# Stick-breaking attention: groups of two heads in a ring of four in place of groups of four heads in a ring of two

## The diff under test

A group has two heads, and `zs` and `sp` hold four groups, which is the same memory. TensorE makes the scores of group s in step s, its sums in step s+2 and its values in step s+4; VectorE scales in step s, adds and masks in step s+1 and subtracts in step s+2; ScalarE takes Abs, Exp, Ln in step s and the last Exp in step s+3. The order of TensorE's and ScalarE's work inside a step stays; VectorE now makes `sp` of the last group before it subtracts from the one before.

```diff
-SB_GROUP = 4
+SB_GROUP, SB_RING = 2, 4
+SB_STEPS = SB_HEADS // SB_GROUP
...
-            ("zs", [P, 2 * SB_GROUP, BLK], F32), ("sp", [P, 2 * SB_GROUP, BLK], F32)])
+            ("zs", [P, SB_RING * SB_GROUP, BLK], F32), ("sp", [P, SB_RING * SB_GROUP, BLK], F32)])
... TensorE
-            for step in range(SB_HEADS // SB_GROUP + 2):
-                for stage, lag in ((sb_values, 2), (sb_scores, 0), (sb_later, 1)):
-                    if 0 <= step - lag < SB_HEADS // SB_GROUP:
+            for step in range(SB_STEPS + 4):
+                for stage, lag in ((sb_values, 4), (sb_scores, 0), (sb_later, 2)):
+                    if 0 <= step - lag < SB_STEPS:
... ScalarE
+            for step in range(SB_STEPS + 3):
+                if step < SB_STEPS:
+                    g = sb_slots(step)
                     act.wait_ge(sb_read, (step + 1) * SB_GROUP)
-                    if step >= 2:
-                        act.wait_ge(later_done, (step - 1) * SB_GROUP)
+                    if step >= SB_RING:
+                        act.wait_ge(later_done, (step - SB_RING + 1) * SB_GROUP)
                     me.link(f(sp[:, g, :], zs[:, g, :], ACT.Abs))
                     me.link(f(sp[:, g, :], sp[:, g, :], ACT.Exp, scale=-1.0))
                     f(sp[:, g, :], sp[:, g, :], ACT.Ln, bias=1.0).then_inc(soft_abs, 1)
-                if step >= 1:
-                    g = slice(((step - 1) % 2) * SB_GROUP, ((step - 1) % 2 + 1) * SB_GROUP)
-                    act.wait_ge(logit_ready, step)
+                if step >= 3:
+                    g = sb_slots(step - 3)
+                    act.wait_ge(logit_ready, step - 2)
                     f(zs[:, g, :], zs[:, g, :], ACT.Exp).then_inc(share_ready, 1)
... VectorE
+            for step in range(SB_STEPS + 2):
+                if step < SB_STEPS:
+                    if step >= SB_RING:
+                        dve.wait_ge(sb_pv, (step - SB_RING + 1) * SB_GROUP)
                     for h in range(step * SB_GROUP, (step + 1) * SB_GROUP):
                         dve.wait_ge(sb_scored, h + 1)
...
+                if 1 <= step <= SB_STEPS:
+                    g = sb_slots(step - 1)
+                    dve.wait_ge(sb_read, step * SB_GROUP)
+                    dve.wait_ge(soft_abs, step)
                     me.link(stt(out=sp[:, g, :], in0=zs[:, g, :], scalar=0.0, in1=sp[:, g, :], op0=ALU.max, op1=ALU.add))
                     tt(sp[:, g, 0:P], sp[:, g, 0:P], keep_g, ALU.mult)
                     tt(sp[:, g, T:BLK], sp[:, g, T:BLK], keep_g, ALU.mult).then_inc(soft_ready, 1)
+                if step >= 2:
+                    for h in range((step - 2) * SB_GROUP, (step - 1) * SB_GROUP):
...
+                    dve.wait_ge(later_read, (step - 1) * SB_GROUP)
+                    g = sb_slots(step - 2)
+                    tt(zs[:, g, 0:P], zs[:, g, 0:P], drop_g, ALU.add)
+                    tt(zs[:, g, T:BLK], zs[:, g, T:BLK], drop_g, ALU.add).then_inc(logit_ready, 1)
```

More of the change, by code:

```diff
@@ L905, in sb_later @@
                     pe.wait_ge(later_read, h - 1)
-                b, l = 2 + h % 2, sp[:, h % (2 * SB_GROUP), :]
+                b, l = 2 + h % 2, sp[:, h % (SB_RING * SB_GROUP), :]
                 mm(PS[:, b, 0:T], tri_after[:, :], l[:, 0:T], True, False)
@@ L915, in sb_values @@
                 b, c0 = 4 + kt // 2, (kt % 2) * T
-                v, share = v1[:, :, h * HD:(h + 1) * HD], zs[:, h % (2 * SB_GROUP), :]
+                v, share = v1[:, :, h * HD:(h + 1) * HD], zs[:, h % (SB_RING * SB_GROUP), :]
                 mm(PS[r, b, c0:c0 + T], v[:, 0, :], share[:, 0:T], True, False)
                 mm(PS[r, b, c0 + P:c0 + T], v[:, 1, :], share[:, T:BLK], False, True).then_inc(sb_pv, 1)
-            for step in range(SB_HEADS // SB_GROUP + 2):
-                for stage, lag in ((sb_values, 2), (sb_scores, 0), (sb_later, 1)):
-                    if 0 <= step - lag < SB_HEADS // SB_GROUP:
+            for step in range(SB_STEPS + 4):
+                for stage, lag in ((sb_values, 4), (sb_scores, 0), (sb_later, 2)):
+                    if 0 <= step - lag < SB_STEPS:
                         for h in range((step - lag) * SB_GROUP, (step - lag + 1) * SB_GROUP):
@@ L1223, in _, with sb_slots @@
             me.barrier()
-            for step in range(SB_HEADS // SB_GROUP + 1):
-                if step < SB_HEADS // SB_GROUP:
-                    g = slice((step % 2) * SB_GROUP, (step % 2 + 1) * SB_GROUP)
+            def sb_slots(group):
+                return slice((group % SB_RING) * SB_GROUP, (group % SB_RING + 1) * SB_GROUP)
+            for step in range(SB_STEPS + 3):
+                if step < SB_STEPS:
+                    g = sb_slots(step)
                     act.wait_ge(sb_read, (step + 1) * SB_GROUP)
-                    if step >= 2:
-                        act.wait_ge(later_done, (step - 1) * SB_GROUP)
+                    if step >= SB_RING:
+                        act.wait_ge(later_done, (step - SB_RING + 1) * SB_GROUP)
                     me.link(f(sp[:, g, :], zs[:, g, :], ACT.Abs))
@@ L1727, in _, with sb_slots @@
             drop_g = drop_t[:, :].unsqueeze(1).broadcast_to([P, SB_GROUP, P])
[L1728 to L1731, removed]
+            def sb_slots(group):
+                return slice((group % SB_RING) * SB_GROUP, (group % SB_RING + 1) * SB_GROUP)
+            for step in range(SB_STEPS + 2):
+                if step < SB_STEPS:
+                    if step >= SB_RING:
+                        dve.wait_ge(sb_pv, (step - SB_RING + 1) * SB_GROUP)
                     for h in range(step * SB_GROUP, (step + 1) * SB_GROUP):
                         dve.wait_ge(sb_scored, h + 1)
[L1734 to L1747, removed]
+                        ts(zs[:, h % (SB_RING * SB_GROUP), :], PS[:, h % 2, 0:BLK], HD ** -0.5, None, ALU.mult).then_inc(sb_read, 1)
+                if 1 <= step <= SB_STEPS:
+                    g = sb_slots(step - 1)
+                    dve.wait_ge(sb_read, step * SB_GROUP)
+                    dve.wait_ge(soft_abs, step)
                     me.link(stt(out=sp[:, g, :], in0=zs[:, g, :], scalar=0.0, in1=sp[:, g, :], op0=ALU.max, op1=ALU.add))
@@ L1750, in _ @@
                     tt(sp[:, g, T:BLK], sp[:, g, T:BLK], keep_g, ALU.mult).then_inc(soft_ready, 1)
+                if step >= 2:
+                    for h in range((step - 2) * SB_GROUP, (step - 1) * SB_GROUP):
+                        z = zs[:, h % (SB_RING * SB_GROUP), :]
+                        dve.wait_ge(later_done, h + 1)
+                        tt(z, z, PS[:, 2 + h % 2, 0:BLK], ALU.subtract).then_inc(later_read, 1)
+                    dve.wait_ge(later_read, (step - 1) * SB_GROUP)
+                    g = sb_slots(step - 2)
+                    tt(zs[:, g, 0:P], zs[:, g, 0:P], drop_g, ALU.add)
+                    tt(zs[:, g, T:BLK], zs[:, g, T:BLK], drop_g, ALU.add).then_inc(logit_ready, 1)
             split_banks(KT, 4)
```

## The program it belongs to

```python
SEQ, N_HEADS, HEAD_DIM, BLOCK_Q = 256, 16, 64, 128

def stick_breaking_attention(x, w_qkv, w_o):
    qkv = jnp.einsum("bsd,de->bse", x, w_qkv).reshape(b, s, 3, N_HEADS, HEAD_DIM)
    ...
    for blk in range(s // BLOCK_Q):
        ...
        z = jnp.einsum("bhqd,bhkd->bhqk", qb, kb) * scale
        causal = s_idx < t_idx
        log_keep = jnp.where(causal, jax.nn.log_sigmoid(-z), 0.0)
        later = lax.cumsum(log_keep, axis=3, reverse=True) - log_keep
        a = jnp.where(causal, jnp.exp(jax.nn.log_sigmoid(z) + later), 0.0)
        outs.append(jnp.einsum("bhqk,bhkd->bhqd", a, vb))
    ...
    return jnp.einsum("bse,ed->bsd", o, w_o)
```

## Baseline

| | us |
|---|---|
| time, median of 3 runs | 2494.86 (2494.44 to 2496.07) |
| the profiled execution | 2494.01, its span 2492.3 |
| the attention, first score matmul to the last of the values | 753.89 to 826.93 |
| 752 to 827, busy: PE, DVE, ACT | 43.19, 35.65, 35.33 |
| 752 to 827, granted TensorE clock | 0.72 |
| ScalarE table loads in the attention | 9 of 1.28 |
| one head's scores scaled from PSUM to `zs` on VectorE (128x384) | 0.55 |
| one group of four on VectorE: the addition in `sp`, each mask | 1.76, 0.69 |

### Its profile

How to read it: one execution, slowest core, us unless ns; L and a number is a source line. 1 busy time by engine, 2 the same in 40 slices (tenths; PEclk the granted TensorE clock), 3 DMA queues, 4 the chain that set the end, 5 groups by cost and what they waited for, 6 DMA issues and landing times.

```text
span 2492.3 us, 30658 instructions
## 1 busy us (share of the span) xinstructions
PE 2032.0 (82%) x11898; PEld 1485.1 (60%) x11898; DVE 884.2 (35%) x1824; ACT 724.4 (29%) x1158; POOL 81.0 (3%) x99
## 2 busy tenths in 40 slices
PE   6769888888696679888887569877999869778997
PEld 6755444444394544444443468675897868577896
DVE  4941111111344321111111555544444456434443
ACT  4320100101245211001001345333544445334452
POOL 1900000000000000000000000000000000000000
PEclk9979999999797779999998789788999989788998
DMA  7157999999840559999998432242455423223551
GB/s 258 35 205 297 422 422 422 422 422 421 336 162 26 188 205 421 422 422 422 422 422 348 119 127 91 69 129 76 155 176 158 132 92 111 84 68 114 173 183 54
DMA packets 146941, 575.32 MB, mean 231 GB/s; under 512 B 12578, under 2 KB 24764, under 8 KB 97692
## 3 DMA queue, kind: packets, MB, share of 16 engines
q1 hardware_dynamic: 144636, 566.72, 59.6%
q0 software_dynamic: 2208, 7.28, 1.0%
HBM read 572.91 MB, written 1.05 MB: 230 GB/s over the span
## 4 chain that ended last, share of the span: by engine, by line
PE 59%; DMA 18%; DVE 10%; ACT 5%; SPq 4%; issue 2%; DVEq 0%; ACTq 0%; POOL 0%; PEldq 0%; PEld 0%; POOLq 0%
PE PS L626 56%; DMA raw_more<-in_expert_w_up_dram 11%; DMA raw<-in_expert_w_up_dram 6%; SPq L495 4%; DVE gb L1508 1%; DVE w_lo L1410 1%; PE PS L700 1%; DVE al L1432 1%; ACT PS L1094 1%; ACT L1094 1%; ACT sp L1094 1%; PE PS L1017 1%; ACT ah L1094 0%; PE PS L953 0%; DVE x L1468 0%
## 5 line engine op out<-in xcount | busy, mean ns | idle before, releaser
L1410 DVE TENSOR_TENSOR w_lo<-raw,w_hi 128x1024 fp32r<-128x1024 f32 (+3 forms) x324 | 379.8, 1179 | 422.6 <-ACT w_hi L1089 419.7
L1089 ACT ACTIVATE w_hi<-raw 128x1024 fp32r<-128x1024 f32 (+3 forms) x324 | 326.0, 1015 | 396.8 <-PE PS L626 376.3
L626 PE MATMUL PS<-ah,w_hi 128*128 128x256 f32 x1216 | 354.2, 291 | 15.9 <-DVEq L398 8.3
L626 PE MATMUL PS<-al,w_hi 128*128 128x256 f32 x1216 | 351.4, 289 | 0.0
L626 PE MATMUL PS<-ah,w_lo 128*128 128x256 f32 x1216 | 351.1, 289 | 0.0
L626 PEld LDWEIGHTS PS<-ah,w_hi 128*128 128x128 f32 x1216 | 241.0, 198 | 18.4 <-DVE al L1432 9.0
L626 PEld LDWEIGHTS PS<-al,w_hi 128*128 128x128 f32 x1216 | 240.9, 198 | 0.1
L626 PEld LDWEIGHTS PS<-ah,w_lo 128*128 128x128 f32 x1216 | 240.5, 198 | 0.0
L626 PE MATMUL PS<-raw_more,xe 128*32 128x512 f32 x1024 | 137.1, 642 | 51.7 <-DMA raw_more<-in_expert_w_up_dram 51.7
L626 PE MATMUL PS<-w_hi,ah 128*128 128x512 f32 (+4 forms) x408 | 159.8, 392 | 22.3 <-DVEq L398 13.9
L626 PE MATMUL PS<-raw,xe 128*32 128x512 f32 x1024 | 140.3, 660 | 45.4 <-DMA raw<-in_expert_w_up_dram 43.7
(11 more groups left out here) (312 smaller groups left out, 2519.7 us busy)
## 6 DMA issues: line engine op xcount, KB each, us to landing
raw<-in_expert_w_up_dram SPq DMA_DIRECT2D x128, 1024.0 KB, 25.9
raw_more<-in_expert_w_up_dram SPq DMA_DIRECT2D x128, 1024.0 KB, 26.2
raw<-in_expert_w_down_dram SPq DMA_DIRECT2D x64, 1024.0 KB, 23.2
raw_more<-in_expert_w_down_dram SPq DMA_DIRECT2D x64, 1024.0 KB, 22.9
raw<-in_mlp_w_dram SPq DMA_DIRECT2D x128, 512.0 KB, 3.9
raw<-in_cross_wkv_dram SPq DMA_DIRECT2D x32, 512.0 KB, 4.0
raw<-in_odd_w_qkv_dram SPq DMA_DIRECT2D x24, 512.0 KB, 8.4
raw<-in_even_w_in_dram SPq DMA_DIRECT2D x20, 512.0 KB, 9.4
```

What stands on the lines that cost most here:

```text
L626: return pe.matmul(outp, lhsT, rhs, start=start, stop=stop, skip_group_check=True)
L1089: act.activation(tile_view(w_hi, d % CNV, d), tile_view(raw, slots[n], d), ACT.Copy).then_inc(hi_ready, 1)
L1410: dve.tensor_tensor(tile_view(w_lo, d % CNV, d), tile_view(raw, slots[n], d), tile_view(w_hi, d % CNV, d), ALU.subtract).then_inc(lo_ready, 1)
```

## A guess before measuring

The prediction took the attention as bound by a loop through ScalarE, TensorE and VectorE, not one engine. Its sum ended at 831 against 826.9, 4 us more, taken as 2.6 for some short trips: 2497.5 us, range 2491 to 2503.

## Measured

About level: a run takes 0.19% more time than it did.

The changed kernel takes 2501.16 us (median of 20 runs, 2494.84 to 2503.55), the kernel before in the same sessions 2496.01 us (20 runs, 2490.69 to 2499.87). The ratio is 1.0019, 95% interval 1.0013 to 1.0026: about 4.7 us slower. The page of the profiled execution (2503.32 us) gives

A forecast was written before the change was run, and what follows sets the result against it.

The forecast's parts named there:

- the slow clock: TensorE's slower pace after some 5 us of idleness, held likelier in steps 4 to 7; hand-overs then take 4.3 us.
- The added loads: ScalarE's table loads of 1.28 us in the attention rise from 9 to 17, adding 10 us.
- the loop through all engines: Attention's bound: ScalarE's last Exp, TensorE's values and new scores, VectorE's scaling into the same slot, then the next Abs.
- The trip: From ScalarE's last Exp through TensorE and VectorE to the next Abs: four waits, steps 4 to 7, 4.3 us each.
- some short trips: Some waits in steps 4 to 7 would be short, so 2.6 us more was taken in place of 4.
- the plain sum: ScalarE's attention timeline added up at the slower pace: it ends at 831 against 826.9, 4 us more.
- the tail: End of the attention after step 7: sums of two groups, subtractions, Exp and values, about 11 us.
- The way to the other side: Shorter bursts keep TensorE's clock up, trips take 3 us or less and overlap more of the tail: 2492 us.
- the fast pace: TensorE at its faster pace throughout the attention: trips about 3.0 us, end near 825, 2 us less than before.
- The small terms: In the attention: 768-column activations about 0.85 us each, ScalarE starts 1.6 us earlier, steps 0 to 3 end at 778.8.

## Review

### Why the prediction was near, and where it missed

**The main cause.** The change halves the group that ScalarE works at, and ScalarE must change its function table twice for each group. In the profile it loads 17 tables in place of 9, each 1.28 us, and all of them lie on the chain. That is 10.3 us added, with 3.1 us for 32 activations of 0.84 us in place of 16 of 1.48 us; against it stand 6.0 us less of waiting, 1.6 us of earlier start and 0.9 us at the end. The attention went from 73.04 to 77.97 us. With the loads held at nine and all else of the change in place it took 64.11 us, and the program was faster than before (2484.4 against 2493.9 us, ratio 0.9963). For that, Exp stood in place of Ln in every second group, so that the values were not those of the reference. Of the 13.9 us that this took off the attention 10.3 are the loads; 4.1 came with a faster TensorE, and 0.8 went to a new wait (0.3 is not assigned). Taking away the waits or the slow clock alone also made the kernel faster than before, but both stood in the kernel before as well, and the eight loads did not.

**The added loads were booked rightly; what a load costs in the kernel before was not asked.** The forecast added 8 loads, 10 us, and the trace has 10.3. In the kernel before most loads stood in time in which ScalarE would have waited anyway: with Exp in place of Ln, so that 8 of its 9 loads went, its attention fell from 73.04 to only 70.16 us, since the last Exp of a group then waited for VectorE instead (1.77, 2.73 and 2.91 us). I had expected 9.5 us less. The same edit in the changed kernel, where 16 of 17 loads went, took 23.35 us off its attention. The two groupings have a different bound: in groups of four the loop through all engines, in groups of two ScalarE's own line plus four waits.

The Trainium skill, in "ScalarE: Activation LUTs", section "What ACT_TABLE_LOAD costs", gives about 1283 ns for the load, which the 1.28 us of each load here bears out. It adds a drain of about 1380 ns for every switch, 2.66 us in all. The trace differs: the next activation starts 0.01 us behind the load and the load 0.02 us behind the activation before it, so that here a switch costs 1.28 us. An estimate by the page's 2.66 us for each switch would have the eight add 21 us.

The same page, in "Table sets: the hidden batching unit", advises to batch activations by set. What fewer switches are worth here the kernel with nine loads in place of 17 shows: 13.9 us of its attention, 10.3 of them the loads themselves. The page also names a set that holds exp and ln together. In this program as built a load stands between every Exp and Ln; no run here shows the other set.

**The trip remains: right.** The forecast said that the scores of group k still wait for the Exp that is ScalarE's last work in step k-1, so that it waits in steps 4 to 7, 4.3 us each at the slow clock. The trace has four waits of 4.35 us, and steps of 10.38 us where 10.3 were forecast. With that Exp one step earlier, and 17 loads as before, the waits were gone: a step took 5.92 us, the attention 57.75 us, the program 2479.45 against 2495.23 us (ratio 0.9928). So the trips, 17.4 us, are the largest wait that the change left in place, though the change did not add to the waits: ScalarE waited 31.8 us between its activations in the kernel before, and 25.8 in this one.

**The clock: half right.** The forecast held the slow pace for likelier, but counted on some short trips and took 2.6 us in place of the 4 us that its own sum gave. That step failed: none was short. The granted clock was 0.50 to 0.53 in all four trips, each behind more than 5 us in which TensorE idled. The measured 4.93 us, and about 4.7 in the program, are what the plain sum said, with 0.9 us more in the tail (11.9 us from the end of the fifth group's last Exp, against 11). The forecast of 2497.5 us was 3.7 below the 2501.16 measured: 1.4 us by this step, 0.9 by the tail, and 1.2 because the kernel before took 2496.01 us in 20 runs and not the 2494.86 of the first three. The ratio of 1.0019 falls within the 0.2% that the forecast held likeliest, but at its edge. The way to the other side, shorter bursts that keep the clock up, did not happen by itself. With unused matmuls in the idle time it did: the granted clock was 1.00 in the trips, which took 2.94 us against the 3.0 forecast for this case, the attention took 69.40 us, 3.6 less than in the kernel before where the forecast had 2 less for the fast pace, and the program was faster than the kernel before (ratio 0.9976). The end near 825 us that the forecast gave for the fast pace leaves some 10 us for the tail; it took 8.9. But the slow clock is older than the change. Its mean over the attention rose, from 0.72 to 0.78, and the same treatment took 6.3 us from the attention of the kernel before, against 8.6 from the changed one. By these profiles 2.3 us of the loss could hang on the clock. By whole programs it could be more: the older kernel with unused matmuls gained only 1.5 us (ratio 0.9991, interval 0.9981 to 1.0001). How much of the loss is the clock's is not settled.

The Trainium skill, in "TensorE: Matmul & The Clock Gate", section "Part 1: The HAM clock gate", describes a gate that runs the array at 1.2 GHz when it has been idle and at 2.4 GHz when it is busy. The trips agree: 0.51 behind 5.19 us of idleness, 1.00 behind 1.26.

**The small terms** held. An activation of 768 columns took 0.84 us (forecast 0.85), ScalarE started 1.56 us earlier (1.6), and the first four groups took 22.43 us from the first Abs to the first last Exp's end (22.8).

### What to carry to other kernels

Before a group is made smaller, count what is paid once for each group on the engine that will then be the bound, table loads above all: here eight more of 1.28 us stand between a loss of 0.19% and, with nine loads in place of 17, a gain of 0.37%. And where a ring of buffers is made deeper, follow one slot around all engines and look where its last reader stands in each engine's order: four slots let the first four groups through, but after them every group waited, as the Exp that leads to a slot's release was the last work before the step that needs it; with that Exp one step earlier the attention took 20 us less.

### What the runs showed of the hardware that was not expected

A table load can cost much less than its duration, where the engine would have waited anyway: in the kernel before, taking 8 loads (10.3 us) away made the attention only 2.9 us shorter. In the changed kernel unused matmuls that fill 4 us of each 9 us step of TensorE made the whole kernel faster, by 8.6 us of its attention; the granted clock was 1.00 in the trips in place of 0.50 to 0.53, and two heads of values took 0.88 us with them and 1.56 without.
